# Prompt attention: the value product with keys by queries moving, two heads side by side on halves of TensorE's columns

## Chip, cores and metric

One core of a Trainium2 chip runs the whole program. The metric is device microseconds for one execution. Engines are named as the profile names them: PE (TensorE matmuls), PEld (TensorE weight loads), DVE (VectorE), ACT (ScalarE), POOL (GpSimd), SP (SyncE, which issues most transfers).

## What is computed

One step of a two-layer decoder for a prompt of 1024 tokens and 8 sample tokens. The change lies in the attention of the prompt, of which there are two forms. In the first layer, 8 heads of 64 features in 2 key groups attend to three sets of keys (63 compressed keys, all earlier keys, a window of 512), each with a softmax of its own, and the three outputs are added with gates. In the second layer, 16 heads attend to a window of 128 with a sink term in the softmax's sum. All 16 blocks of 64 keys of this prompt are chosen by the selected branch, so that it is plain causal attention.

```python
def masked_softmax(s, mask):
    s = jnp.where(mask, s.astype(jnp.float32), -jnp.inf)
    m = jnp.max(s, axis=-1, keepdims=True)
    ...
    e = jnp.exp(s - m)
    d = jnp.sum(e, axis=-1, keepdims=True)
    return e / jnp.where(d > 0, d, 1.0)
...
    o_c = jnp.einsum('bgrqn,bngd->bqgrd', p_c.astype(vc.dtype), vc)
...
    o_s = jnp.einsum('bgqrkj,bgqkjd->bqgrd', p_s.astype(v_sel.dtype), v_sel)
...
    o_w = jnp.einsum('bgrqw,bwgd->bqgrd', p_w.astype(vw.dtype), vw)
    return gates[..., 0:1] * o_c + gates[..., 1:2] * o_s + gates[..., 2:3] * o_w
```

## The kernel before

The program is a row of stages, each a block in which every engine has its own instruction list and the engines meet through semaphores. `stage_attend` runs twice: for the first layer (`layer_a`, line 2943) with 8 heads and three branches, and for the second (`layer_c`, line 1494) with 16 heads and one branch, called "swa" in the code. Both run alone: the stages before and after them meet them at barriers.

Inside, the work is a list of tasks (line 1099): query tile i (128 queries, 8 of them), head, branch. Task t goes through a pipeline whose order is written out by hand, one step for each task, and every engine walks the same steps:

- PE forms the scores (line 1285): stationary are the queries, split into a high and a low part (128 rows), moving are the keys. The scores are negated, 128 queries by up to 1024 keys, in two of the eight PSUM banks; two tasks fit. The wait ahead of it is for the exponential of task t-2.
- DVE adds bias or mask and takes the minimum (lines 1341, 1362), which gives the negated maximum `negmax`.
- ACT takes the exponential into `pbuf` (line 1419), three of which are in turn.
- Two steps on, PE transposes the probabilities by 128 columns (line 1303) into one of two banks (4 and 5), four blocks to a group, and ACT and DVE copy the groups in turn into `pt` (line 1196). A bank is used again when the copy of two groups ago is done.
- Three steps on, PE multiplies them with the values (line 1323): stationary is a block of `pt` (128 keys by 128 queries), moving are 65 columns: 64 features and a column of ones, which gives the sum of the row. POOL lays these 65 columns out at the start of the stage (lines 1236 to 1243). All operands are float32, for which the trace shows each product as two passes, each with a weight load and a matmul.
- Two heads of the first layer (6 tasks) or four of the second (4 tasks) make a unit. When its last product is done, DVE takes the sums, their reciprocals, the gates (lines 1379 to 1389) and scales the 128 queries by features in one multiply (lines 1386, 1393). In the first layer POOL then adds the three branches (lines 1260, 1265).
- At the end of a query tile PE transposes the tile's outputs to features by queries (four blocks in the first layer, eight in the second, line 1303 as well), and ACT and DVE copy them into `oT` (line 1192).

ACT also splits the next tile's queries in three casts (lines 1404 to 1406) at the fifth task of a tile.

Of the kernel before, what the change touches and what calls it, by code (L numbers as in the profile page):

```python
# [22 lines left out]
P = 128  # L23
# [1069 lines left out]
def stage_attend(k, qT, n_heads, branches, oT, gates, space, probs_space, prefetch=None):  # L1093


    nc = k.nc
    nb = len(branches)
    per_group = n_heads // G
    tasks = [(i, h, b) for i in range(TT) for h in range(n_heads) for b in range(nb)]
# [7 lines left out]
    feat = n_heads // 2  # L1107
    VW = HD + 1
    widest = 2 * P if swa else TT * P
# [12 lines left out]
    groups, of_step, of_task, of_tile = [], [], {}, {}  # L1122
    for t in range(n_steps):
        mine = []
        if 0 <= t - 2 < n:
            m = len(key_tiles(t - 2))
            for g0 in range(0, m, 4):
                of_task[t - 2] = len(groups)
                mine.append(len(groups))
                groups.append((t - 2, None, g0, min(4, m - g0)))  # L1130
        if t >= 6 and (t - 5) % per_tile == 0:
            i = (t - 5) // per_tile - 1
            for f0 in range(0, feat, 4):
                of_tile[i] = len(groups)
                mine.append(len(groups))
                groups.append((None, i, f0, 4))
        of_step.append(mine)

    with ExitStack() as st:
        btab, pt = space(n_heads, 2 * P), space(2, TT, P)  # L1140
        pbuf, obuf = probs_space(3, widest), probs_space(2, n_heads * HD)
        vbuf = probs_space(TT, nb - 1 if not swa else 1, G, VW)
        vcmp = k.sb(st, "v_cmp", [P, G, VW])
# [5 lines left out]
        tmp = k.sb(st, "scaled", [P, 2, per_unit, HD])  # L1149
        half = k.sb(st, "half_sum", [P, 2, unit_heads, HD])  # L1150
# [11 lines left out]
        s_qh, s_q, s_sin, s_ev, s_half, s_o, s_v, s_v0, s_p0 = (k.sem(x) for x in (  # L1162
            "q_high", "q_split", "sink_in_ready", "heads_scaled", "half_summed", "heads_out", "values_laid",
            "values_zeroed", "probs_zeroed"))
# [10 lines left out]
        def heads_out(unit):  # L1175
            return k.ps[:, 6 + unit % 2, 0:per_unit * VW].rearrange("p (a c) -> p a c", c=VW)

        def unit_out(unit):
            i, u = divmod(unit, units_tile)
            c0 = u * unit_heads * HD  # L1180
            return obuf[:, i % 2, c0:c0 + unit_heads * HD].rearrange("p (h d) -> p h d", d=HD)

        def copy_groups(eng, par, t):
            copy = eng.tensor_copy if par else eng.copy
            for gi in of_step[t]:
                if gi % 2 != par:
                    continue
                task, i, a, m = groups[gi]
                bank = k.ps[:, 4 + gi % 2, 0:m * P]
                eng.wait_ge(s_tr, gi + 1)  # L1190
                if task is None:
                    copy(oT[:, a:a + 4, i * P:(i + 1) * P], bank.rearrange("p (f q) -> p f q", q=P)).then_inc(s_pt[par], 1)
                else:
                    if task >= 2:
                        eng.wait_ge(s_pv, task - 1)
                    copy(pt[:, task % 2, a:a + m, :].rearrange("p a b -> p (a b)"), bank).then_inc(s_pt[par], 1)  # L1196

        with nc.Block() as block:
# [10 lines left out]
            def _(pool):  # L1209
                pool.memset(farmask[:, :], 0.0).then_inc(s_mask0, 1)  # L1210
                pool.memset(cmask[:, :, :], 0.0).then_inc(s_mask0, 1)
                pool.memset(vcmp[:, :, :], 0.0).then_inc(s_v0, 1)
                pool.memset(vbuf[:, :, :, :, HD:VW], 1.0).then_inc(s_v, 1)
# [18 lines left out]
                pool.wait_ge(s_v0, 1)  # L1232
                laid = 1
                for b, br in enumerate(branches):
                    if br["kind"] == "cmp":
                        pool.memset(vcmp[0:NCK, :, HD:VW], 1.0).then_inc(s_v, 1)
                        dst, src = vcmp[0:NCK, :, 0:HD], br["v"].rearrange("p (g d) -> p g d", d=HD)
                        pool.tensor_copy(dst, src).then_inc(s_v, 1)
                        laid += 2
                    else:  # L1240
                        for g in range(G):
                            dst, src = vbuf[:, :, max(0, b - 1), g, 0:HD], br["v"][:, :, g * HD:(g + 1) * HD]
                            pool.tensor_copy(dst, src).then_inc(s_v, 1)
                        laid += G
                pool.wait_ge(s_v, laid)

                for i in range(TT):
# [7 lines left out]
                    for unit in range(i * units_tile, (i + 1) * units_tile):  # L1255
                        parts = tmp[:, unit % 2, :, :].rearrange("p (h b) d -> p h b d", b=nb)
                        pool.wait_ge(s_ev, unit + 1)
                        if unit >= 2:
                            pool.wait_ge(s_o, unit - 1)
                        pool.tensor_tensor(half[:, unit % 2, :, :], parts[:, :, 0, :], parts[:, :, 1, :],  # L1260
                                           ALU.add).then_inc(s_half, 1)
                        if i >= 2 and unit % units_tile == 0:
                            pool.wait_ge(s_tr, of_tile[i - 2] + 1)
                        pool.wait_ge(s_half, unit + 1)
                        pool.tensor_tensor(unit_out(unit), half[:, unit % 2, :, :], parts[:, :, 2, :],
# [3 lines left out]
            def _(pe):  # L1269
                for t in range(n_steps):  # L1270
# [17 lines left out]
                    for gi in of_step[t]:  # L1288
                        task, i, a, m = groups[gi]
# [3 lines left out]
                        if task is None:  # L1293
                            if a == 0:
                                pe.wait_ge(s_ev if swa else s_o, (i + 1) * units_tile)
                            src = obuf[:, i % 2, :]
                        else:
                            pe.wait_ge(s_exp, task + 1)
                            if task < 3:
                                pe.wait_ge(s_p0, 1)  # L1300
# [1770 lines left out]
```

## Time and profile before

| | us |
|---|---|
| median of 3 runs (3383.80 to 3388.50) | 3387.08 |
| profiled execution, its own time | 3384.78 |
| profiled execution, span | 3383.0 |
| first layer's attention, first score to last output copy | 830.6 to 1144.6 |
| second layer's attention, the same | 2300.3 to 2481.7 |
| mean granted clock of TensorE | 0.916 of 2.4 GHz |

The profiled execution's own time is its span and 1.8 us around it. Times inside a profile count from the start of the span. The clock has two levels, 1.2 and 2.4 GHz; a profile shows them as 0.50 and 1.00 of full speed.

### The profile page before, as it was taken

The page shows a single profiled execution, that of the slowest core. Times are in us where ns is not written, and L with a number is a line of the kernel's source. Part 1 is how long each engine was busy: PE and PEld are TensorE (multiplying, and loading weights), DVE is VectorE, ACT ScalarE, POOL GpSimd, SP SyncE. Part 2 cuts the span into 40 slices and gives each one's busy share as a digit, 9 for nine tenths or more (in the row PEclk, how much of TensorE's full clock was granted, in tenths as well). Part 3 has the DMA queues.
Part 4 walks back from the last instruction along what each step waited for, and adds up shares of the span by engine and source line. Part 5 has one row for each costly group of instructions (what it writes and reads, how often), then busy time and mean ns, then how long its engine had stood idle before and what let it go on. Part 6 is the DMA issues. An engine that isn't in the chain of part 4 may idle for free. (4 is left out here: it accounts for less than half of the span.)

```text
span 3383.0 us, 51359 instructions
## 1 busy us (share of the span) xinstructions
PE 3002.4 (89%) x19609; PEld 2852.4 (84%) x19609; DVE 1524.6 (45%) x3275; ACT 960.0 (28%) x1714; POOL 833.7 (25%) x636
## 2 busy tenths in 40 slices
PE   6798888544999979999999999956879999999999
PEld 3797888424999669999999999925869999999998
DVE  4154775362777543441441443175652541341441
ACT  2222444413555323211120223035633211111111
POOL 1312444231211113222222223152203222222121
PEclk7898999755899979999999999967879999999999
DMA  3413544005000431111111111100011111111112
GB/s 104 117 39 92 153 148 123 15 10 160 1 2 1 168 116 45 44 43 50 50 41 52 44 46 48 34 14 26 1 47 45 38 50 50 44 42 52 44 47 74
DMA packets 270295, 195.90 MB, mean 58 GB/s; under 512 B 56596, under 2 KB 260462, under 8 KB 263583
## 3 DMA queue, kind: packets, MB, share of 16 engines
q1 hardware_dynamic: 262486, 143.06, 14.8%
q0 software_dynamic: 6912, 50.33, 4.2%
q8 instruction: 106, 1.74, 0.2%
q14 instruction: 58, 0.48, 0.0%
q10 hardware_dynamic: 733, 0.30, 0.0%
HBM read 173.49 MB, written 24.39 MB: 58 GB/s over the span
## 5 line engine op out<-in xcount | busy, mean ns | idle before, releaser
L556 PE MATMUL ps<-xf_hi,w_hi 128*128 128x344 f32 x2352 | 756.5, 322 | 9.9 <-POOL w_lo L547 9.9
L558 PE MATMUL ps<-xf_hi,w_lo 128*128 128x344 f32 x2352 | 752.9, 320 | 0.0
L557 PE MATMUL ps<-xf_lo,w_hi 128*128 128x344 f32 x2352 | 752.2, 320 | 0.0
L547 POOL TENSOR_TENSOR w_lo<-w_raw,w_hi 128x1024 fp32r<-128x1024 f32 (+1 forms) x162 | 384.9, 2376 | 1476.0 <-ACT w_hi L543 1476.0
L556 PEld LDWEIGHTS ps<-xf_hi,w_hi 128*128 128x128 f32 x2352 | 443.3, 188 | 11.3 <-issue 11.2
L557 PEld LDWEIGHTS ps<-xf_lo,w_hi 128*128 128x128 f32 x2352 | 443.3, 188 | 0.7 <-issue 0.7
L558 PEld LDWEIGHTS ps<-xf_hi,w_lo 128*128 128x128 f32 x2352 | 443.2, 188 | 0.0
L556 PE MATMUL ps<-hid_hi,w_hi 128*128 128x344 f32 x1056 | 339.4, 321 | 0.0
L558 PE MATMUL ps<-hid_hi,w_lo 128*128 128x344 f32 x1056 | 337.6, 320 | 0.0
L557 PE MATMUL ps<-hid_lo,w_hi 128*128 128x344 f32 x1056 | 336.9, 319 | 0.0
L543 ACT CAST w_hi<-w_raw 128x1024 fp32r<-128x1024 f32 (+1 forms) x162 | 165.6, 1022 | 386.6 <-PE ps L558 384.0
L901 DVE TENSOR_TENSOR hbuf<-ps,rstd 128x344 f32<-128x344 f32 x132 | 67.7, 515 | 353.4 <-PE ps L558 353.4
L800 ACT ACTIVATE conv<-conv 128x1032 f32<-128x1032 f32 x44 | 47.0, 1067 | 607.0 <-DVE conv L913 607.0
L556 PEld LDWEIGHTS ps<-hid_hi,w_hi 128*128 128x128 f32 x1056 | 198.6, 188 | 0.5
L558 PEld LDWEIGHTS ps<-hid_hi,w_lo 128*128 128x128 f32 x1056 | 198.5, 188 | 0.0
L557 PEld LDWEIGHTS ps<-hid_lo,w_hi 128*128 128x128 f32 x1056 | 198.3, 188 | 0.0
L959 DVE TENSOR_TENSOR hT<-hT,ps 128x344 f32 x96 | 49.2, 512 | 285.9 <-PE ps L558 285.9
L1970 PE MATMUL ps<-chunksT,w1s 128*128 128x128 f32 x1024 | 143.0, 285 | 14.4 <-ACT chunksT L2098 13.5
L1970 PEld LDWEIGHTS ps<-chunksT,w1s 128*128 128x128 f32 x1024 | 130.9, 200 | 17.8 <-issue 8.9
L1903 POOL COPY grouped<-chunks 128x512 f32<-128x512 f32 x128 | 101.4, 800 | 174.8 <-PE ps L1961 158.7
L922 DVE TENSOR_TENSOR hid_lo<-conv,hid_hi 128x344 f32 (+1 forms) x132 | 99.9, 757 | 97.0 <-ACT hid_hi L804 97.0
L1323 PE MATMUL ps<-kvT,s_space 128*128 128x65 f32 x1056 | 137.6, 275 | 1.1 <-DVE s_space L1196 0.7
(531 smaller groups left out, 5620.5 us busy)
## 6 DMA issues: line engine op xcount, KB each, us to landing
w_raw<-in_ffn_w_up_dram SPq DMA_DIRECT2D x44, 512.0 KB, 3.8
w_raw<-in_ffn_w_gate_dram SPq DMA_DIRECT2D x44, 512.0 KB
w_raw<-in_ffn_w_down_dram SPq DMA_DIRECT2D x32, 448.0 KB, 3.6
w_raw<-in_ffn_w_down_dram SPq DMA_DIRECT2D x16, 512.0 KB, 3.9
w_raw<-in_a_w_in_dram SPq DMA_DIRECT2D x14, 512.0 KB, 4.2
w_raw<-in_c_w_in_dram SPq DMA_DIRECT2D x10, 512.0 KB, 4.0
residual<-hT SPq DMA_DIRECT2D x1, 4128.0 KB
hT<-residual SPq DMA_DIRECT2D x1, 4128.0 KB, 16.7
```

What stands on the lines that cost most here:

```text
L543: act.copy(self.parts.hi[:, slot, 0:kt, :], self.raw[:, slot, 0:kt, :]).then_inc(self.s_hi, 1)
L547: pool.tensor_tensor(self.parts.lo[:, slot, 0:kt, :], self.raw[:, slot, 0:kt, :], self.parts.hi[:, slot, 0:kt, :].bitcast(F32), ALU.subtra ...
L556: pe.matmul(psum, w_hi, x_hi, start=(a == 0), stop=False)
L557: pe.matmul(psum, w_hi, x_lo, start=False, stop=False)
L558: ins = pe.matmul(psum, w_lo, x_hi, start=False, stop=(a == kt - 1))
L800: act.activation(z[:, :], z[:, :], ACT.Gelu_apprx_tanh).then_inc(s_gelu, 1)
L901: dve.tensor_tensor(hb[:, 2 + c * CH:2 + (c + 1) * CH], k.ps[:, c, 0:CH], r[:, chunk(c)], ALU.mult).then_inc(s_free, 1)
L922: dve.tensor_tensor(hid.lo[:, bass.ds(it, 1), chunk(c)], z[:, chunk(c)].unsqueeze(1), hid.hi[:, bass.ds(it, 1), chunk(c)].bitcast(F32), AL ...
L959: dve.tensor_tensor(h, h, k.ps[:, 3 * s + c:3 * s + c + 1, 0:CH], ALU.add).then_inc(s_free, 1)
L1323: ins = pe.matmul(out, pt[:, v % 2, x, :], value, start=(x == 0), stop=(x == len(kts) - 1))
L1903: pool.tensor_copy(R[:, x, :].rearrange("p (s d) -> p s d", d=HD), src[:, x // 2, x % 2]).then_inc(s_r, 1)
L1970: ins = pe.matmul(sums(x)[:, h * P:(h + 1) * P], w1s[:, x // 2, 4 * half + a, :], xT[:, n % NXT, a, :], start=(half == 0 and a == 0), stop ...
```

## The change

The value product is turned round. Stationary are now the 64 columns of the values as they lie in the rows of keys, and moving is the block of `pt` with its 128 queries, so that the output is 64 features by 128 queries. The two heads of a pair (even and odd) have the same values; the even head's output goes to PSUM rows 0 to 63 and the odd head's to rows 64 to 127, that is to the lower and upper half of PE's columns. The tasks are ordered so that the two heads of a pair follow one another for each branch, and the products of both are issued together in every second step. `pt` has four buffers instead of two.

The output now lies as `oT` wants it, so the transposes at the end of a tile and `obuf` go. The column of ones goes, and with it POOL's layout of the values; the sums of the rows are accumulated by ACT with the exponential. The factors (reciprocal of the sum, times the gate) lie with the queries down the rows, and are wanted along the columns: PE spreads them with one product for each task of a unit, stationary the factor repeated to 64 columns, moving the identity. Three blocks of 128 columns in the first layer, two in the second, go through the same two banks and copies as the transposes, and DVE's final multiply takes the output from PSUM and the spread factors from SBUF. In the second layer it writes `oT` itself, in the first POOL's second addition does.

```diff
-    tasks = [(i, h, b) for i in range(TT) for h in range(n_heads) for b in range(nb)]
+    tasks = [(i, 2 * pair + odd, b) for i in range(TT) for pair in range(n_heads // 2) for b in range(nb)
+             for odd in range(2)]
...
+    blocks = per_unit // 2
...
-        if t >= 6 and (t - 5) % per_tile == 0:
-            i = (t - 5) // per_tile - 1
-            for f0 in range(0, feat, 4):
-                of_tile[i] = len(groups)
-                mine.append(len(groups))
-                groups.append((None, i, f0, 4))
+        unit = (t - 3) // per_unit - 1
+        if (t - 3) % per_unit == 0 and 0 <= unit < n_units:
+            mine.append(len(groups))
+            groups.append((None, unit, 0, blocks))
...
+        def factors(unit, slot):
+
+            return fac[:, unit % 2, slot:slot + 1].to_broadcast([P, HD])
+
+        def value(br, kti, g):
+            if br["kind"] == "cmp":
+                return br["v"][:, g * HD:(g + 1) * HD]
+            return br["v"][:, kti, g * HD:(g + 1) * HD]
...
                 if task is None:
-                    copy(oT[:, a:a + 4, i * P:(i + 1) * P], bank.rearrange("p (f q) -> p f q", q=P)).then_inc(s_pt[par], 1)
+                    if unit >= 2:
+                        eng.wait_ge(s_ev, unit - 1)
+                    copy(spread[:, unit % 2, :, :].rearrange("p a q -> p (a q)"), bank).then_inc(s_pt[par], 1)
...
                         if task is None:
-                            if a == 0:
-                                pe.wait_ge(s_ev if swa else s_o, (i + 1) * units_tile)
-                            src = obuf[:, i % 2, :]
...
+                            pe.wait_ge(s_fac, unit + 1)
+                            for x in range(m):
+                                for odd in range(2):
+                                    ins = pe.matmul(bank[odd * HD:(odd + 1) * HD, x * P:(x + 1) * P], factors(unit, 2 * x + odd),
+                                                    k.ident[:, :], start=True, stop=True)
+                            ins.then_inc(s_tr, 1)
+                            continue
...
-                    if 0 <= t - 3 < n:
-                        v = t - 3
...
+                    if 0 <= t - 3 < n and t % 2 == 0:
+                        first = t - 4
...
                         for x, kti in enumerate(kts):
-                            value = vcmp[:, g, :] if width(v) == NCK else vbuf[:, kti, max(0, b - 1), g, :]
-                            ins = pe.matmul(out, pt[:, v % 2, x, :], value, start=(x == 0), stop=(x == len(kts) - 1))
+                            for odd in range(2):
+                                out = heads_out(unit)[odd * HD:(odd + 1) * HD, slot // 2, :]
+                                ins = pe.matmul(out, value(branches[b], kti, g), pt[0:keys, (first + odd) % 4, x, :],
+                                                start=(x == 0), stop=(x == len(kts) - 1))
...
-                    if t >= 4 and (t - 3) % per_unit == 0 and (t - 3) // per_unit <= n_units:
-                        unit = (t - 3) // per_unit - 1
+                    unit = (t - 1) // per_unit - 1
+                    if (t - 1) % per_unit == 0 and 0 <= unit < n_units:
...
-                        dve.wait_ge(s_pv, (unit + 1) * per_unit)
+                        dve.wait_ge(s_exp, (unit + 1) * per_unit)
...
+                    unit = (t - 4) // per_unit - 1
+                    if (t - 4) % per_unit == 0 and 0 <= unit < n_units:
...
+                        dve.wait_ge(s_pv, (unit + 1) * blocks)
...
+                        dve.tensor_tensor(out, heads_out(unit), spread[:, unit % 2, :, :], ALU.mult).then_inc(s_ev, 1)
...
-                        act.activation(pbuf[:, t % 3, 0:width(t)], scores(t), ACT.Exp, scale=-1.0,
-                                       bias=negm[:, unit % 3, slot:slot + 1]).then_inc(s_exp, 1)
+                        if slot == 0 and unit >= 3:
+                            act.wait_ge(s_fac, unit - 2)
+                        act.activation(pbuf[t % 3][:, 0:width(t)], scores(t), ACT.Exp, scale=-1.0,
+                                       bias=negm[:, unit % 3, slot:slot + 1],
+                                       accum_out=sums[:, unit % 3, slot:slot + 1]).then_inc(s_exp, 1)
```

On GpSimd the layout of the values (lines 1213, 1236 to 1243) goes, and its two additions take blocks of 128 queries.

## Rows read from the trace of the kernel before

**Rows 1.** Busy time by stretch, both attention stages: us, engines, then PEclk.

```profile
830.00:870.00 40.00, 36.24 (x176) 35.20 (x176) 18.91 (x98) 20.28 (x56) 11.80 (x19) 0.50 0.30 113
870.00:910.00 40.00, 38.55 (x303) 35.56 (x303) 31.67 (x132) 24.06 (x60) 8.01 (x14) 1.00 0.01 2
...
2298.00:2322.00 24.00, 11.62 (x53) 10.74 (x53) 11.84 (x51) 9.50 (x22) 8.12 (x5) 0.50 0.14 39
```

**Rows 2.** Busy time, one unit each: tiles 0, 1, 6, 7; second layer.

```profile
843.63:849.63 6.00, 6.00 (x32) 5.96 (x32) 3.52 (x19) 2.69 (x9) 0.91 (x2) 0.50 0.01 4
876.40:881.80 5.40, 5.21 (x45) 4.85 (x44) 4.12 (x20) 3.24 (x10) 0.92 (x2) 1.00 0.01 2
...
1055.63:1067.64 12.01, 12.01 (x100) 11.57 (x99) 8.64 (x28) 6.10 (x11) 0.91 (x2) 1.00 0.00 0
1105.60:1118.50 12.90, 12.90 (x107) 12.25 (x105) 9.05 (x27) 6.32 (x11) 0.91 (x2) 1.00 0.00 1
...
2361.42:2365.70 4.28, 4.23 (x37) 3.99 (x36) 3.56 (x14) 2.97 (x8) 0.00 (x0) 1.00 0.00 0
```

**Rows 3.** Groups by line: the value products of both layers.

```profile
L1323 PE MATMUL ps<-kvT,s_space 128*128 128x65 f32 x1056 | 137.6, 275 | 1.1 <-DVE s_space L1196 0.7 <-ACT s_space L1196 0.4
...
L1323 PE MATMUL ps<-probs_space,attend_space 128*128 128x65 f32 x480 | 78.9, 289 | 6.3 <-DVE attend_space L1196 2.9 <-ACT attend_space L1196 2.0
...
L1323 PE MATMUL ps<-v_cmp,s_space 128*128 128x65 f32 x128 | 23.6, 269 | 0.0
```

**Rows 4.** PE in order of time, query tile 6: products of two sizes.

```profile
1054.53 0.34 PE L1323 MATMUL ps<-v_cmp,s_space 128*128 128x65 f32 x2
1054.67 0.47 PE L1285 MATMUL ps<-k_sel_hi,q_split 128*128 128x512 f32 x1
...
1056.12 1.67 PE L1323 MATMUL ps<-kvT,s_space 128*128 128x65 f32 x14
1057.60 0.48 PE L1285 MATMUL ps<-k_win_hi,q_split 128*128 128x512 f32 x1
```

**Rows 5.** PE in order of time, one task of the second layer.

```profile
2361.91 0.36 PE L1285 MATMUL ps<-ck_hi,q_split 128*128 128x256 f32 x1
...
2362.86 0.39 PE L1285 MATMUL ps<-ck_hi,q_split 128*128 128x256 f32 x1
```

**Rows 6.** PE in order of time, 397 us: products on opposite halves.

```profile
397.02 0.50 PE L1970 MATMUL ps<-chunksT,w1s 128*128 128x128 f32 x3
397.45 0.65 PE L2022 MATMUL ps<-hids,w2c 64*64 64x256 f32 x4
398.02 0.54 PE L2026 MATMUL ps<-w2c,hids 64*128 64x64 f32 x3
```

**Rows 7.** PE in order of time: 64-column products, both halves, one half.

```profile
1219.81 0.79 PE L2787 MATMUL ps<-sel_pT,sel_v 128*64 128x4 f32 x12
...
2500.81 1.00 PE L1585 MATMUL ps<-swa_pT,swa_rows 128*64 128x8 f32 x8
```

**Rows 8.** PE in order of time, 1150 to 1182 us: transposes, 64-column products.

```profile
1150.95 0.66 PE L2727 MATMUL ps<-ident,win_rows 128*128 128x128 f32 x4
1151.53 1.07 PE L2731 MATMUL ps<-win_kT,qb 128*64 128x512 f32 x2
1152.54 0.66 PE L2727 MATMUL ps<-ident,win_rows 128*128 128x128 f32 x4
...
1157.89 1.93 PE L2731 MATMUL ps<-win_kT,qb 128*64 128x512 f32 x4
...
1181.61 1.97 PE L2766 MATMUL ps<-ident,sel_rows 128*128 128x128 f32 x16
```

**Rows 9.** PE in order of time: second layer, end of a tile.

```profile
2356.29 1.10 PE L1303 MATMUL ps<-ident,probs_space 128*128 128x128 f32 x8 [2.35 <-ACT attend_space L1196]
```

**Rows 10.** Groups by line, ACT: an accumulator read after an activation.

```profile
L1564 ACT ACTIVATION_READ_ACCUMULATOR swa_p<-swa_sc,swa_small 128x1 f32 x1 | 0.2, 186 | 0.0
```

**Rows 11.** DVE in order of time: a copy of three blocks.

```profile
909.34 0.56 DVE L1196 COPY s_space<-ps 128x384 f32<-128x384 f32 x1
```

More of the change, by code:

```diff
@@ L1106, in stage_attend @@
     units_tile = n_heads // unit_heads
[L1107 to L1109 removed]
+    blocks = per_unit // 2
+    most = 2 if swa else TT
     def key_tiles(t):
@@ L1148, in stage_attend @@
         fac = k.sb(st, "factors", [P, 2, per_unit])
-        tmp = k.sb(st, "scaled", [P, 2, per_unit, HD])
-        half = k.sb(st, "half_sum", [P, 2, unit_heads, HD])
+        tmp = k.sb(st, "scaled", [P, 2, blocks, P])
+        half = k.sb(st, "half_sum", [P, 2, P])
         sin = k.sb(st, "sink_in", [P, 2, per_unit])
@@ L1175, in heads_out @@
         def heads_out(unit):
[L1176 to L1181, printed above, removed]
+            return k.ps[:, 6 + unit % 2, 0:blocks * P].rearrange("p (a q) -> p a q", q=P)
+        def factors(unit, slot):
[4 more added lines that the diff above has]
+            return br["v"][:, kti, g * HD:(g + 1) * HD]
         def copy_groups(eng, par, t):
@@ L1187, in copy_groups @@
                     continue
-                task, i, a, m = groups[gi]
+                task, unit, a, m = groups[gi]
                 bank = k.ps[:, 4 + gi % 2, 0:m * P]
@@ L1259, in _ @@
                             pool.wait_ge(s_o, unit - 1)
[L1260 to L1263, printed above, removed]
+                        pool.tensor_tensor(half[:, unit % 2, :], parts[:, 0, :], parts[:, 1, :], ALU.add).then_inc(s_half, 1)
                         pool.wait_ge(s_half, unit + 1)
-                        pool.tensor_tensor(unit_out(unit), half[:, unit % 2, :, :], parts[:, :, 2, :],
+                        pool.tensor_tensor(oT[:, unit % units_tile, i * P:(i + 1) * P], half[:, unit % 2, :], parts[:, 2, :],
                                            ALU.add).then_inc(s_o, 1)
@@ L1288, in _ @@
                     for gi in of_step[t]:
-                        task, i, a, m = groups[gi]
+                        task, unit, a, m = groups[gi]
                         if gi >= 2:
@@ L1328, in _ @@
                 link = Chain(dve, s_dve)
-                dve.memset(pbuf[:, :, 0:P], 0.0).then_inc(s_p0, 1)
+                for x in range(3):
+                    dve.memset(pbuf[x][:, 0:P], 0.0).then_inc(s_p0, 1)
                 dve.wait_ge(s_mask, 2)
@@ new lines, in _ @@
+                    unit = (t - 4) // per_unit - 1
+                    if (t - 4) % per_unit == 0 and 0 <= unit < n_units:
+                        i, u = divmod(unit, units_tile)
+                        dve.wait_ge(s_pv, (unit + 1) * blocks)
+                        group = next(gi for gi, x in enumerate(groups) if x[1] == unit)
+                        dve.wait_ge(s_pt[group % 2], group // 2 + 1)
+                        if swa:
+                            out = oT[:, u * blocks:(u + 1) * blocks, i * P:(i + 1) * P]
+                        else:
```

92 lines of the change are left out of this document (36 added, 56 removed).

## Prediction

> **What bounds the kernel now.** I read the busy time by stretch first, then single units, then PE in order of time. In the first layer's attention PE is busy nearly throughout, also in tile 0, where its clock stands at the low level; in the second layer's first tile it is low too, and PE waits at the start [rows 1]. One unit of query tile 6 takes 12.01 us, all of it PE's, with DVE busy for 8.64 and ACT for 6.10; in tile 1 it is 5.40 with 5.21 of PE. A unit of the second layer takes 4.28 us, PE 4.23, DVE 3.56, ACT 2.97 [rows 2]. A busy PE may hide waits, so I test it with sums. A clean task of the second layer takes 0.95 us from its first score to the next task's [rows 5], four of them 3.8; so PE is the bound there with some 0.48 us a unit to spare, and in the first layer it is the bound with next to nothing to spare. The sum below is therefore made on PE.
>
> The value products are the 1,664 passes of line 1323 (1,056, 128 and 480) [rows 3], two for each key tile and head. A product of 7 key tiles (14 passes) takes 1.48 us until the next score starts, one of one tile 0.14 [rows 4]: 0.223 us for each further tile, and 0.083 less than that for the first. For two heads and K key tiles each, that is 0.447 K - 0.167.
>
> **The change, part by part.** *A pass of the new product* streams 128 columns. Transposes stream as many: 16 take 1.97 us and 4 take 0.66, so 0.109 each; 512 columns of a 64-column product cost (1.93 - 1.07)/2 = 0.43 a pass, a quarter of it 0.108 [rows 8]. I take 0.11.
>
> *Do the two halves run side by side?* No product before has this very form. At 397 us two products for opposite halves, four passes of 256 columns, leave PE to the next line after 0.57 us [rows 6]; one after the other they would need four times half of 0.43, 0.86. With 128 rows, 12 passes that alternate between halves take 0.79 us, 0.066 each, and 8 on one half 1.00, 0.125 each, both at the clock's low level [rows 7]. So yes: two passes for the price of one, and a key tile of two heads costs 0.22 us instead of 0.447. The other end, no overlap, is 0.44.
>
> *What going from 128 columns to 64 and back costs.* Around 1151 us four transposes and two 64-column passes repeat every 1.59 us (1152.54 - 1150.95). Their own time is 4 x 0.109 + 2 x 0.43 = 1.30; the rest, 0.29, is one entry and one return [rows 8]. At 397 us the last 128-column pass starts at 397.24 (three from 397.02, 0.11 apart) and the next at 398.02: 0.78, of which 0.11 is its own and 0.43 the two pairs of passes, leaves 0.24 [rows 6]. In the present kernel the same places cost nothing beyond the passes [rows 4]. I take 0.29, as it was measured between transposes and products like these; bounds 0.22 and 0.30. The step order puts such a block once in each pair of heads and branch, and once more for the spread factors, which fall in odd steps and so never beside a product: 4 blocks in a unit of the first layer, 3 in one of the second, 224 in all.
>
> The Trainium skill (TensorEngine Tiling, Tiling Modes, Key Properties) says that a change of tiling mode drains the engine, and gives no price; the 0.29 agrees with it. The same page (When to Use Tiling, with Theoretical Speedup) counts this swap with column tiling as up to twice as fast; by that factor alone, without the drain, the time would be the 3,338 us of the first rival.
>
> *First layer, a unit.* Three products: 3 x 0.29 + 0.22 K against 0.447 K - 3 x 0.167, with K the sum over the branches: +1.37 - 0.227 K. Spread: 12 passes in 6 pairs, 0.29 + 6 x 0.11 = +0.95. Together +2.32 - 0.227 K. K is 1 + (i+1) + min(i+1, 5): 3, 5, 7, 9, 11, 12, 13, 14 for the eight tiles, 74 in all. Tile 1 loses 1.2 us a unit, tile 7 gains 0.9; four units a tile: 4 x (8 x 2.32 - 74 x 0.227) = **+7.0**. Tile 0 runs at half the clock [rows 1], so its 1.64 counts twice: **+6.6**.
>
> *Second layer, a unit* (two pairs, K = 2 each): 2 x (0.457 - 0.454) for the products, nothing gained; spread 8 passes in 4 pairs, 0.29 + 0.44 = 0.73. 28 units x 0.74 = **+20.6**; the 4 of tile 0 have K = 1 and half the clock, 2 x 1.19 each: **+9.5**.
>
> *Removed:* 32 and 64 output transposes x 0.109 = **-10.5**; eight of them stand in a row at the end of a tile, 1.10 us [rows 9]. Their copies and POOL's layout of the values lay beside PE.
>
> *Work that I cost at nothing.* ACT reads its accumulator after each exponential: nearest row 0.186 us [rows 10], 320 times, 60 us. A unit of the second layer goes from 2.97 to 3.7 of 4.3, one of tile 6 from 6.1 to 7.2 of 12 [rows 2]: hidden under PE. If ACT were the bound, all 24 us of the second layer would show. The copies of the spread factors (0.56 for three blocks [rows 11]) fall half on DVE, half on ACT: some 0.2 us a unit more on DVE in the second layer, 3.8 of 4.3. The final multiply has the shape that it had. PE's wait for the factors follows DVE's work by two steps.
>
> *Idle time and new waits.* The 0.48 us to spare in the second layer's unit can take up between none and all of its extra; I take half, 28 x 0.24 = **-7**. Against that the pairing lets DVE do two long reductions in a row, and its copies, for which PE's transposes wait, come behind them in DVE's list, while the long products of PE that used to stand between fall only in every second step. In tiles 4 to 7 this could cost 0 to 1 us a unit; in tiles 1 to 3 PE has some 0.2 us a unit to give [rows 2]. I put the two against each other, at nothing.
>
> Sum: 7.0 + 6.6 + 20.6 + 9.5 - 10.5 - 7 = **+26 us** on the execution's own 3,384.8: **3,411 us** (the median of the runs is 2.3 us higher than that execution, which is left aside).
>
> **Rivals.**
> 1. *The return to 128 columns is hidden, and the halved product comes through.* Without the 0.29 the 224 blocks (and 28 of the first tiles once more) give back 73 us: 3,338. It decides from a price below 0.19 us a block; between there and 0 the kernel is faster. For it: long streams follow in every block. Against it: two places, with streams of 512 and 256 columns, show 0.24 and 0.29 in the same clock state. This is also what the page's factor would give. Chance 0.13.
> 2. *Idle time takes up the extra, and the clock rises in the first tiles.* All 0.48 us in the second layer (-7 more), 0.2 us in each of the twelve units of tiles 1 to 3 (5.40 less 5.21, -2), and the first tiles at the full clock, as both halves stream at once (-6.6 and half of 9.5): 3,391, no change that can be measured. For it: DVE and ACT have room in every unit. Against it: PE's shares in [rows 2]. Chance 0.20.
> 3. *The halves don't overlap* when both stream 128 rows at length. 296 + 120 key tiles x 0.22 and the spread 32 x (0.66 + 0.44) more: +127, 3,538. Only the short streams of [rows 7] had 128 rows. Chance 0.06.
> 4. *DVE's order becomes the bound*: 0.5 us a unit in the 24 units from tile 2 on, 3,423. It lies in my range and is part of the forecast.
>
> **The numbers.** The forecast, with rival 4 and the lower block price of 0.22 (252 x 0.07 = -18, 3,393), has 0.58 and lies between 3,393 and 3,440. Rival 2 has 0.20, 1 has 0.13, 3 has 0.06; 0.03 is for what I don't see. Left out of the range may be rival 3 and most of rival 1, so 3,376 to 3,443. A difference of 0.2%, about 7 us, is what a measurement of this kernel can tell from none. Faster: rival 1 and a third of rival 2, 0.20. Same: the rest of rival 2 and a little of the forecast, 0.17. Slower: 0.63.
>
> **What would show it.** In the new trace: starts of the products' passes in pairs some ns apart, pairs 0.11 us apart (if singly, rival 3); 0.2 us from the last transpose to the first pass of a block, and 0.2 us from the last pair to the next score; a unit of tile 1 longer by about 1 us, of tile 7 shorter by up to 0.9; a unit of the second layer at 4.6 to 5.0 us; 320 accumulator reads of 0.19 us that nobody waits for. The prediction is wrong if blocks return without a gap, if PE waits for DVE's copies by more than 1 us a unit, or if the clock in the steady tiles falls.

## Result and profile after

The changed kernel takes 3407.31 us (median of 5 runs, 3404.51 to 3414.67) against 3387.08, a ratio of 1.0064 with a 95% interval from 1.0049 to 1.0079: 20 us slower, where 26 were forecast. The profiled execution has a span of 3408.2 us for 3383.0. The first layer's attention goes from 832.6 to 1161.95 us, 329.4 for 314.0 (+15.4; forecast +10.1), the second layer's from 2319.3 to 2505.35, 186.0 for 181.4 (+4.6; forecast +16.1). The other 5 us of the profiled pair lie outside these two stretches: 2.0 ahead of the first, 1.7 between them and 1.5 behind the second. So the total came out near the forecast, but from other places.

One unit each of the changed kernel, from one final multiply on DVE to the next, busy time: tiles 0, 1, 5 and 7 of the first layer, two successive units of the second (to be held against [rows 2]; columns as in [rows 1]):

```profile
848.20:855.84 7.64, 7.64 (x44) 5.46 (x42) 3.69 (x19) 3.06 (x15) 0.91 (x2) 0.50 0.01 3
884.67:891.26 6.59, 6.23 (x59) 4.43 (x56) 4.38 (x23) 4.12 (x17) 0.91 (x2) 1.00 0.02 4
1040.42:1051.67 11.25, 10.94 (x108) 9.06 (x106) 7.62 (x28) 7.31 (x19) 0.92 (x2) 1.00 0.01 2
1113.41:1125.72 12.31, 12.05 (x116) 9.63 (x115) 8.48 (x29) 7.37 (x19) 0.91 (x2) 1.00 0.01 2
2390.41:2395.33 4.92, 4.63 (x48) 3.35 (x44) 3.73 (x17) 3.23 (x13) 0.00 (x0) 1.00 0.00 0
2395.33:2399.42 4.09, 4.08 (x42) 3.05 (x40) 3.43 (x16) 3.34 (x12) 0.00 (x0) 1.00 0.00 0
```

Tile 0's unit went from 6.00 to 7.64, still at the low clock. In the second layer, between tile changes, units of 4.1 (3.95 to 4.39) and 4.93 us now alternate, where before they took 4.30. PE has gaps in the first layer that it didn't have.

PE in order of time, a task with spread and one with value product of the second layer, and the long value product of tile 6:

```profile
1067.48 1.75 PE L1315 MATMUL ps<-kvT,kvrows 128*64 128x128 f32 x28
1069.15 0.30 PE L1275 MATMUL ps<-k_cmp_hi,q_split 128*128 128x64 f32 x1
...
2388.56 0.38 PE L1296 MATMUL ps<-ident,probs_space 128*128 128x128 f32 x2
2388.87 0.66 PE L1287 MATMUL ps<-ident,factors 128*64 128x128 f32 x8
2389.46 0.39 PE L1275 MATMUL ps<-ck_hi,q_split 128*128 128x256 f32 x1
2389.68 0.28 PE L1275 MATMUL ps<-ck_lo,q_split 128*128 128x256 f32 x1
2389.80 0.38 PE L1296 MATMUL ps<-ident,attend_space 128*128 128x128 f32 x2
2390.11 0.66 PE L1315 MATMUL ps<-probs_space,ckvrows 128*64 128x128 f32 x8
2390.70 0.38 PE L1275 MATMUL ps<-ck_hi,q_split 128*128 128x256 f32 x1
```

28 passes of two heads take 1.67 us (1069.15 - 1067.48), where one head's 14 took 1.48 [rows 4]: the halves run side by side. A block costs 0.31 - 0.22 = 0.09 us between the transposes and its first pass, and 0.59 - 4 x 0.109 = 0.15 more up to the next score: 0.245, for the 0.29 that I took.

ACT's accumulator reads of the changed kernel, groups by line (two of four), then what PE waited for from 866 to 1190 us, by line (us in total, times, longest):

```profile
L1424 ACT ACTIVATION_READ_ACCUMULATOR s_space<-ps,negmax 128x1 f32 x128 | 25.4, 199 | 0.0
L1424 ACT ACTIVATION_READ_ACCUMULATOR attend_space<-ps,negmax 128x1 f32 x86 | 16.7, 195 | 0.0
```

```profile
PE ps L1296 <- DVE kvT L1205: 8.3, 8, 1.2
PE ps L1296 <- ACT kvT L1205: 4.3, 6, 1.3
PE ps L1275 <- ACT s_space L1424: 3.6, 3, 1.6
```

The old kernel's first layer has some 2 us of such waits between 870 and 1140 us, those of the value product included; here the three lines are 16, and 19 with the value product's. Where ACT ends them, at a tile's end, the rows in order of time are these (first layer, then second):

```profile
1062.84 0.60 ACT L1407 CAST q_split<-qT 64x512 fp32r<-64x512 f32 x1
1063.47 0.62 ACT L1408 CAST q_split<-qT 64x512 fp32r<-64x512 f32 x1
1064.12 0.61 ACT L1409 CAST q_high_odd<-qT 64x512 fp32r<-64x512 f32 x1
1064.75 0.59 ACT L1205 COPY kvT<-ps 128x512 f32<-128x512 f32 x1
...
1065.39 0.98 PE L1296 MATMUL ps<-ident,s_space 128*128 128x128 f32 x7 [1.29 <-ACT kvT L1205]
...
2377.01 1.03 ACT L1407 CAST q_split<-cqT 64x1024 fp32r<-64x1024 f32 x1
...
2379.13 1.04 ACT L1409 CAST q_high_odd<-cqT 64x1024 fp32r<-64x1024 f32 x1
...
2381.21 0.39 PE L1275 MATMUL ps<-ck_hi,q_split 128*128 128x256 f32 x1 [2.69 <-ACT attend_space L1424]
...
2382.73 2.35 POOL L1234 TENSOR_TENSOR q_split<-cqT,q_high_odd 64x1024 fp32r<-64x1024 f32 x1
...
2383.58 1.52 DVE L1362 TENSOR_TENSOR sink_in<-psink,negmax 128x4 f32<-128x4 f32 x1
...
2385.49 0.44 PE L1296 MATMUL ps<-ident,probs_space 128*128 128x128 f32 x2 [1.29 <-DVE probs_space L1205]
```

ACT's three casts of the next tile's queries stand in a row; the copy and the exponential that PE needs come behind them. This is a suspect that the prediction doesn't have.

### The profile page after: what moved, and what is told of

It reads as the page before. It is cut to its first block and busy times, and to the rows that moved or that the text cites. A ratio compares the mean times of both kernels' runs of the same rounds, so it can differ in the third digit from the quotient of the medians.

```text
span 3408.2 us, 53017 instructions
## 1 busy us (share of the span) xinstructions
PE 3004.7 (88%) x20153; PEld 2772.8 (81%) x20153; DVE 1526.3 (45%) x3299; ACT 993.8 (29%) x2054; POOL 824.6 (24%) x624
## 5 line engine op out<-in xcount | busy, mean ns | idle before, releaser
L359 PE MATMUL ps<-xa_hi,w_hi 128*128 128x344 f32 (+1 forms) x360 | 118.0, 328 | 23.2 <-POOL w_lo L407 19.2
```

The costliest lines, as they stand in the source:

```text
L359: ins = pe.matmul(psum, w(a), x(a), start=(a == 0 and n == 0), stop=(a == kt - 1 and n == 2))
```

## Experiments

The theory at this point: the change costs what PE's passes and blocks add up to, and besides new waits for copies and casts, because a step in two has no value product left to cover them. The rivals: PE isn't the bound, so its sum says little; DVE's order makes the waits; ACT's reads do. Each run is compared with the kernel before on the same chip; the changed kernel stands at 1.0064.

**1. The spread right behind the value product** (one change to the halves less in each unit)

```diff
-        unit = (t - 3) // per_unit - 1
-        if (t - 3) % per_unit == 0 and 0 <= unit < n_units:
+        unit = (t - 4) // per_unit - 1
+        if (t - 4) % per_unit == 0 and 0 <= unit < n_units:
             mine.append(len(groups))
             groups.append((None, unit, 0, blocks))
```

with PE's spread products moved behind the value product of the step, and DVE's final multiply to the step after.

> The spread products are issued right behind the value product of the even steps, where the halves are in use already, so each unit has one change to the halves and back less (32 + 32 changes); DVE's final multiply comes one step later. In the trace of the changed kernel such a change costs 0.245 us beside the passes. Theory 1 (each change costs this on PE, at half clock twice): 28 x 0.245 + 4 x 0.49 = 8.8 us less in the first layer; in the second layer between 0 and 8.8, because its units (4.32 before and after on average) also wait for copies; together 9 to 18 us faster than the changed kernel, about 3393. Rival (the gaps are the start of a burst of weight loads and would stand between product and spread as well, or the units wait for copies anyway): within 3 us of the changed kernel, about 3407.

3436.22 us, ratio 1.0131 [1.0115, 1.0146]: 23 us slower than the changed kernel. Both theories missed. In order of time, PE and then DVE of this kernel, second layer:

```profile
2436.34 0.66 PE L1309 MATMUL ps<-probs_space,ckvrows 128*64 128x128 f32 x8 [0.16 <-issue]
2436.80 0.64 PE L1322 MATMUL ps<-ident,factors 128*64 128x128 f32 x8
2437.36 0.39 PE L1275 MATMUL ps<-ck_hi,q_split 128*128 128x256 f32 x1
...
2437.47 0.42 DVE L1201 COPY probs_space<-ps 128x256 f32<-128x256 f32 x1 [0.77 <-PE ps L1322]
```

On PE the price of a change is confirmed: both blocks take 1.02 us instead of 2 x 0.59, and the second begins with the first one's pitch. But behind the long block without scores DVE stands idle (0.77 us here), and three units of tile 4 grew from 33.94 to 36.28 us. I read this as the loop through the engines losing what PE saves, because the scores come late for DVE and ACT; no run tests this apart.

**2 and 3. DVE's copies ahead of its reductions.** Run 2: in all odd steps, PE transposing before the scores as well; run 3: DVE alone, odd steps of tiles 4 to 7 alone. Run 2's edit on PE, then run 3's on DVE:

```diff
                 for t in range(n_steps):
+                    if t % 2 == 0:
+                        score(t)
...
+                    if t % 2:
+                        score(t)
                     if 0 <= t - 3 < n and t % 2 == 0:
```

```diff
+                def copy_first(t):
+                    return not swa and t < n and tasks[t][0] >= 4 and t % 2 == 1
+
                 for t in range(n_steps):
+                    if copy_first(t):
+                        copy_groups(dve, 1, t)
...
-                    copy_groups(dve, 1, t)
+                    if not copy_first(t):
+                        copy_groups(dve, 1, t)
```

> In odd steps (the ones without a value product) PE transposes before it forms the scores, and DVE copies the transposes before it takes the minimum. Theory 1 (in tiles 4 to 7 PE waits because DVE's copy stands in its list behind the reductions of the odd step): units of tiles 4 to 7, 11.3, 11.7, 12.2 and 12.6 us in the changed kernel, become 0.4 to 0.8 shorter, 6 to 12 us faster in all, about 3398. Rival (the waits at the copies come from ACT, whose casts and exponentials are late, or PE's own passes fill the unit): no change within 3 us, or slower, since the scores of the odd step come later and DVE and ACT with them.

> Tiles 4 to 7 of the first layer alone, odd steps alone: DVE copies the transposed blocks before it takes the minimum of the step's scores (PE's order stays, unlike in the run in which PE transposed first). Theory 1 (the even step's transposes wait for a copy that stands behind the odd step's reductions; the minimum of an odd step can be late, since the long value product follows): the three inner units of tiles 4 to 7, together 33.94, 35.04, 36.58 and 34.62 us in the changed kernel, become 1 to 2.3 us shorter each; 4 to 10 us faster than the changed kernel. Rival (the path of scores, minimum and exponential sets these units too): no change or slower by up to 15 us.

Run 2: 3446.19 us, 1.0169 [1.0153, 1.0186]; run 3: 3422.62 us, 1.0102 [1.0084, 1.0120]. The theory fell twice. What PE waited for in run 3, same stretch as above:

```profile
PE ps L1275 <- ACT s_space L1430: 12.7, 13, 1.6
PE ps L1296 <- ACT kvT L1205: 5.4, 6, 1.5
...
PE ps L1296 <- DVE kvT L1205: 3.1, 8, 0.5
```

The wait for DVE's copies does fall, from 8.3 to 3.1 us, but the wait of the scores for the exponential rises from 3.6 to 12.7: the minimum that now comes later is the more urgent of the two. The three inner units of a tile (those between its four final multiplies) grew by 0.7 to 1.0 us together in tiles 4 to 6 and stayed in tile 7; most of the layer's 11 us of loss stands at the tile changes, where ACT's casts are. The same order with the casts apart was not run.

**4. ACT's three casts in three steps**

```diff
-                    if t < n and t % per_tile == 4 and tasks[t][0] + 1 < TT:
-                        split_queries(tasks[t][0] + 1)
+                    if t < n and t % per_tile in (4, 6, 8) and tasks[t][0] + 1 < TT:
+                        if t % per_tile == 4:
+                            casts = split_queries(tasks[t][0] + 1)
+                        next(casts)
```

> ACT's three casts of the next tile's queries (0.6 us each in the first layer, 1.04 in the second) are issued in three steps, two apart, in place of one after the other. Theory 1 (PE waits at a tile's end because ACT's copy of a transposed group stands behind the three casts): each of the 14 tile changes becomes shorter, by about 1 us in the first layer (one wait of 1.29 there) and 1 to 2.5 us in the second, where the changed kernel has waits of 2.7 and 2.9 us; 12 to 25 us faster than the changed kernel. Rival (what is late at a tile's end is POOL's low part of the queries, which now starts 4 steps later): no change, or up to 20 us slower.

3389.01 us, 1.0001 [0.9992, 1.0010]: 21 us faster than the changed kernel (0.0063 x 3388), as fast as the kernel before. PE's waits for ACT's copies in the first layer fall from 4.3 to 1.3 us, and the tile changes there from 12.66, 12.26, 12.65 and 13.13 us to 10.58, 11.03, 11.26 and 11.73. In the second layer a tile takes 20.3 us for 21.9. PE's waits for ACT's copies in the first layer, this run:

```profile
PE ps L1296 <- ACT kvT L1205: 1.3, 5, 0.3
```

The clock of the second layer, changed kernel and then this one:

```profile
2406.00:2429.00 23.00, 20.02 (x166) 14.75 (x168) 15.56 (x62) 15.63 (x49) 5.69 (x3) 0.87 0.00 1
2429.00:2452.00 23.00, 20.02 (x166) 14.52 (x162) 14.54 (x59) 15.63 (x49) 4.67 (x2) 0.88 0.00 1
```

```profile
2400.00:2450.00 50.00, 45.04 (x406) 31.94 (x402) 39.29 (x148) 38.86 (x123) 9.44 (x4) 1.00 0.01 2
```

PE's longest wait for an exponential at the tile changes falls from 2.7 to 0.8 us, and the drops to the low clock (0.50 of full speed for a part of a stretch makes 0.87) are gone. The clock isn't all of it: one tile's length at the full clock throughout, changed kernel and then this one, differs by 1.6 us:

```profile
2377.50:2399.40 21.90, 17.61 (x166) 12.75 (x164) 15.82 (x59) 15.82 (x50) 4.71 (x2) 1.00 0.01 1
```

```profile
2405.10:2425.40 20.30, 18.03 (x163) 12.77 (x160) 15.95 (x59) 15.41 (x51) 4.72 (x2) 1.00 0.00 1
```

**5. The same in the kernel before**

> The kernel before with ACT's three casts issued in steps 4, 6 and 8 of a tile in place of all in step 4. Theory 1 (in the first layer the old order covers the casts with the long products of every step, the new one, with a product in every second step, doesn't): first layer within 4 us of before's 310.5; in the second layer, where a tile change costs 8.4 to 9.7 us against a unit's 4.3, 14 to 28 us less, as in the changed kernel. In all 14 to 30 us faster than before, about 3365, and so the difference that the change itself makes, both with casts apart, is +15 to +30. Rival (casts in a row harm the new order alone, in both layers): within 4 us of before, and the change with casts apart is then no loss.

3383.85 us, 0.9981 [0.9965, 0.9997], about 6 us faster than before, where 14 to 30 were forecast. In the first layer the tile changes stay as they were (8.48, 11.65, 11.70, 12.30 and 13.79 us from tile 2 on, for 8.38, 11.54, 11.63, 12.26 and 13.79): there the old order pays nothing for the casts in a row. In the second a tile takes 20.3 us, as in run 4, where the clock holds; in other tiles it still drops and they take up to 23.6. Two stretches of this run:

```profile
2380.00:2400.00 20.00, 17.31 (x135) 15.44 (x135) 16.04 (x57) 13.60 (x33) 4.70 (x2) 1.00 0.00 1
2410.00:2430.00 20.00, 17.66 (x117) 16.45 (x117) 15.01 (x54) 11.62 (x28) 4.71 (x2) 0.83 0.00 1
```

With the casts apart in both, the change costs 1.0001 - 0.9981 = 0.20%, some 7 us, with an uncertainty nearly as large (the two intervals together 0.18%); of the 0.64% that it costs as it stands (22 us by the ratio), the other 15 us are the casts. This split depends on the clock. Run 5's executions go with their mean granted clock: the five at 0.917 and 0.918 took 3371.55 to 3381.55 us (middle one 3379.41), the four at 0.912 and 0.913 took 3390.55 to 3393.80, and the profiled one is among these four. Run 4's eleven all have 0.916 to 0.918, and its nine at 0.917 and 0.918 took 3387.22 to 3393.43 (middle one 3389.00). At the same clock, chosen afterwards and on two chips, the change with the casts apart thus costs nearer 10 us than 7, and the casts' part is nearer 12 than 15.

**6. Two heads one after the other in the value product**

```diff
-                        for x, kti in enumerate(kts):
-                            for odd in range(2):
+                        for odd in range(2):
+                            for x, kti in enumerate(kts):
```

> The value product of a pair is issued head by head (all passes for the lower half, then all for the upper) in place of pass by pass in turn. Theory 1 (two passes run side by side only when they stand next to each other in PE's list): every key tile of a pair costs 0.22 us more, 296 + 120 of them, about 91 us slower than the changed kernel, 3498, less where a unit had idle time. Rival (a pass with 64 stationary columns costs half a pass by itself, whichever half it goes to): no change, 3407.

3447.83 us, 1.0173 [1.0157, 1.0188], 37 us slower than the changed kernel: neither 91 nor 0. PE in order of time, seven key tiles a head and then two, then the passes in two stretches of the former (a pass that lies across a limit counts in both):

```profile
1086.70 2.89 PE L1315 MATMUL ps<-kvT,kvrows 128*64 128x128 f32 x28
1089.52 0.30 PE L1275 MATMUL ps<-k_cmp_hi,q_split 128*128 128x64 f32 x1
...
2457.22 0.66 PE L1315 MATMUL ps<-probs_space,ckvrows 128*64 128x128 f32 x8
2457.82 0.39 PE L1275 MATMUL ps<-ck_hi,q_split 128*128 128x256 f32 x1
```

```profile
1086.80:1087.80 1.00, 1.00 (x10) 1.00 0.00 0
1087.80:1088.20 0.40, 0.40 (x9) 1.00 0.00 0
```

Eight passes, four of each head, still take 0.60 us. Of 28, the first ten start singly, then both halves run for a short time. In the single records the upper half's first pass starts at 1087.845, with three of the lower half's 14 still to start; so it is in all 47 products of 6 to 16 passes a head that the trace shows apart. PE looks three passes ahead in its list, and starts a pass for the other half before them. So the overlap is what the long products live on (2.82 us for 1.67), and the interleaved order matters only beyond four passes a head. Added up from the records of both kernels, the products of more than four passes a head take some 34 us longer here, and the first layer grew by 36: the partial overlap accounts for the 37 us. The Trainium skill (TensorE: Matmul & The Clock Gate, Part 3: Packing small matmuls — row/col tiling, The mechanism) has products start and end strictly in the order of the list; these records differ, and they decide.

**7. Without the row sums on ACT**

```diff
-                                       bias=negm[:, unit % 3, slot:slot + 1],
-                                       accum_out=sums[:, unit % 3, slot:slot + 1]).then_inc(s_exp, 1)
+                                       bias=negm[:, unit % 3, slot:slot + 1]).then_inc(s_exp, 1)
```

> The changed kernel without the accumulation of the rows' sums on ACT (the sums are set to one, so the division by them is left out). Theory 1 (the 320 accumulator reads of 0.19 us lie beside PE's work): 0 to 5 us faster than the changed kernel, the rest at tile changes where ACT is late. Rival (ACT's list is on the path of scores, minimum, exponential and next scores, so that each read lengthens a step): 20 to 45 us faster, units of the second layer under 4.0.

3409.85 us, 1.0068 [1.0054, 1.0082]: no difference from the changed kernel that the runs can tell, as forecast.

**8. Without the spread**

```diff
-            mine.append(len(groups))
-            groups.append((None, unit, 0, blocks))
+            pass
```

> The changed kernel without the spread products and their copies (the outputs are multiplied by one, so the division and the gates are left out). Theory 1 (PE is the bound, a spread block costs 0.90 us in the first layer, 0.68 in the second, twice that in the first tiles): 28 x 0.90 + 4 x 1.8 = 32 us in the first layer; in the second up to 19 + 5, of which the units' waits for copies leave a third to none: 32 to 50 us faster than the changed kernel. Rival (in the second layer, and in the first layer's tiles 4 to 7, the path of scores, minimum, exponential and copy sets the time): under 15 us.

3392.77 us, 1.0019 [1.0010, 1.0029]: 15 us faster than the changed kernel, so the rival is nearer. In the first layer 15.4 us go (327.8 to 312.4 from the first score to the last multiply): 7.7 of them in tile 0, 0.6 to 1.1 us for each inner unit of tiles 4 to 7, and nothing in tiles 1 to 3; some of it comes back at longer tile changes (82.1 us for 79.7). In the second layer 4.7 us go, nearly all in its first tile. The layer's total says less than its units, because without the spread the clock drops more there: 0.84 to 0.92 in stretches of 22 us from 2340 to 2473 us, for 0.87 to 1.00 in the changed kernel from 2360 us on. A unit of the second layer without the spread, at the full clock:

```profile
2391.51:2395.93 4.42, 3.71 (x36) 2.80 (x34) 3.29 (x17) 2.78 (x11) 0.00 (x0) 1.00 0.00 0
```

4.42 us with PE busy for 3.71: with the spread two such units take 4.92 + 4.09, 4.5 each. So it isn't PE's sum that sets them; what does, this run doesn't show.

**9. The spread at full width in the first layer** (POOL copies the six factors to 6 x 64 columns, three products take the place of six, without a change to the halves)

```diff
+                                if not swa:
+                                    both = wide[:, unit % 2, 2 * x:2 * x + 2, :].rearrange("p a d -> p (a d)")
+                                    ins = pe.matmul(bank[:, x * P:(x + 1) * P], both, k.ident[:, :], start=True, stop=True)
+                                    continue
```

> In the first layer the stationary of a spread product is both heads' factors side by side, 128 columns (POOL copies the six factors to 6 x 64 columns), so that three products of full width take the place of six on halves; the second layer is as in the changed kernel. Theory 1 (on PE a change to the halves and back costs 0.245 us, and PE is the bound of the first layer): 28 x 0.245 + 4 x 0.49 = 8.8 us faster than the changed kernel. Rival (what PE saves comes back as a wait for DVE's and ACT's copies, as when the spread was put behind the value product): within 3 us of the changed kernel, or slower by POOL's copy.

3405.21 us, 1.0055 [1.0040, 1.0070]. Against the changed kernel this isn't a difference that the runs can tell. In the profile the first layer is 6.7 us shorter (321.1 for 327.8): three units of tiles 0 to 5 by 0.4 to 1.4 us, those of tiles 6 and 7 longer by 0.2 to 0.4. Inconclusive in the time; by the profile PE's saving arrives in part.

**10 and 11. Four score buffers of one bank**, casts apart, in the changed kernel and in the one before

```diff
+            if one_bank(t):
+                return k.ps[:, t % 4, 0:w]
...
+                        if one_bank(t):
+                            if t >= 4:
+                                pe.wait_ge(s_exp, t - 3)
```

> The changed kernel with casts apart, and besides with four score buffers of one bank each where a task has at most 512 keys (tiles 0 to 3 of the first layer, all of the second), so that scores wait for the exponential of four tasks ago, not two. Theory 1 (with two buffers the path of scores, minimum, exponential and next scores holds these units at some 1.05 us a task, whatever PE has to do up to there; behind it stands PE's own sum, 4.23 us a unit of the second layer now): second layer's unit 4.25 to 4.3 for 4.32 (with casts apart 5.02), tiles 1 to 3 of the first layer 0.2 to 0.5 us a unit shorter; 3 to 10 us faster than the changed kernel with casts apart. Rival (not the score buffers but the copies of the transposes hold the units): within 3 us of it, in both forms.

> The kernel before with casts apart and the same four score buffers. Theory 1 (its unit of the second layer has a PE sum of 3.6 to 3.8 us and is held at 4.30 by the same path; the change filled this gap): units 3.7 to 3.95, 28 x 0.35 to 0.6 = 10 to 17 us faster than the kernel before with casts apart, so that the change costs more here than between the two kernels with two buffers: the spread's 0.62 us a unit then shows. Rival (copies of the transposes hold the units): within 3 us of the kernel before with casts apart.

3386.49 us, 0.9993 [0.9982, 1.0003], and 3383.60 us, 0.9988 [0.9977, 0.9999]. Against run 4 and run 5 these are 3 us less and 2 us more, inside the intervals. The changed kernel's units stay (4.07 and 4.9 alternating where no casts stand), so the score buffers don't hold them. The old kernel's undisturbed units go from 4.30 to 4.07, less than I expected, and nothing of it reaches the time: in its profile the clock drops at more of the tile changes than in run 5's. One stretch of run 11:

```profile
2380.00:2400.00 20.00, 17.59 (x116) 16.38 (x117) 14.89 (x53) 12.25 (x29) 2.25 (x2) 0.83 0.00 1
```

**12. Old form in the first layer, new in the second**, casts apart, four score buffers, and in the second layer the engines of the copies fixed:

```diff
-            copy = eng.tensor_copy if par else eng.copy
+            copy = eng.tensor_copy if par != swa else eng.copy
```

> The old form in the first layer, the new form in the second, both with casts apart and four score buffers. Besides, in the second layer the spread's two blocks are two groups, so that a unit has six copies and not five and their order of engines no longer alternates: ACT copies the transposes of odd steps, DVE those of even steps (units of the changed kernel alternate between 4.08 and 4.92 us by who copies the odd step's). Theory 1 (the first layer pays for the new form, the second has idle time for the spread; the slow units are those in which DVE's copy of the odd step stands behind its reduction): first layer near 308 us as in the kernel before with four score buffers, second layer's units all near 4.1, its stage 162 to 167 us for 169.9; 3374 to 3380. Rival (the alternation has another cause, such as the spread's copy itself): units stay at a mean of 4.5, stage 170 or longer, 3380 or more.

3395.71 us, 1.0013 [1.0000, 1.0026]: a miss. The units no longer alternate, but the undisturbed ones all take 4.65. Had DVE's copy of the odd step alone made units slow, all would now take 4.1. But the run also splits the spread's copy in two, so it doesn't say what the cause is. No version tried beats the kernel before by more than 0.2%; the fastest two are the old form with the casts apart, runs 5 and 11.

## Why the prediction was right, and where it was not

- *Pass and halves:* right. 0.109 us a pass, two at once, also for 28 passes; rival 3 is out. Run 6 prices the loss of the overlap.
- *The price of a block:* 0.245 us for 0.29, inside the bounds; over the 252 blocks that the prediction counts this alone is 11 us less. Rival 1 (no gap on the return) is out.
- *Tile 0 of the first layer* (1.64 x 2 a unit, 13.1 us in all): 7.8 found, from the first score to its last unit. Run 8 takes all of it away with the spread (13.01 + 18.73 us for 13.08 + 18.52 before), so the products' part of the term, 5.5 us, was too large; why they cost next to nothing here stays open.
- *Units of the first layer:* tile 1 is longer by 0.6 us a unit (forecast 1.2), tile 7 shorter by 0.3 (forecast up to 0.9). Tiles 4 to 6 are longer by 0.6, 0.3 and 0.1 us where the passes alone gave 0.2 to 0.6 less. That is the wait that I had put at "0 to 1 us a unit" and then set against idle time at nothing: it was there. PE's eight waits of 0.8 to 1.2 us for DVE's copies all stand in the 16 units of tiles 4 to 7, 8.3 us or 0.5 us a unit, the rate of rival 4. Run 3 bears out where they come from (they fall to 3.1 us with the copies first), but the remedy made things worse in runs 2 and 3, so DVE's order of copies and reductions isn't by itself what sets the time. What the units of tiles 4 to 7 wait for in the end stays open; run 8 shows only that PE's load is part of it.
- *Second layer* (20.6 for the spread, less 7 for idle time): wrong. The step that failed is "I take half" of the idle time, and behind it the premise that PE is the bound there: inner units grew by 0.2 us at most where 0.74 less 0.24 was forecast, and run 8 shows that outside the first tile a unit is less than 0.1 us shorter without the spread's 0.68 us of PE. Rival 2 had this part right, taking all of the idle time. What sets these units stays open: four score buffers shorten the old kernel's (run 11) and not the new one's (run 10). The first tile's +9.5 came out at 4.8 from the first score to its last unit, 4.2 of it the spread (run 8).
- *Output transposes* (-10.5): between tiles they were worth nothing. The tile changes got no shorter, 59.2 for 59.4 us in the second layer and 79.7 for 74.6 in the first; only behind the last tile of each layer some 2 us go. The eight transposes of [rows 9] stood behind a wait of 2.35 us for ACT; without them PE waits 2.69 there.
- *The casts:* not in the prediction at all. Runs 4 and 5 show that setting them apart is worth some 21 us in the new order and 6 in the old, the latter with the clock's scatter in it. In the first layer the old order loses nothing to them and the new one 7.9 us (327.8 to 319.9 from the first score to the last multiply); that the product in every step covered them is my reading of it.
- *ACT's reads* at nothing: right (run 7).

So +26 was near +20 by luck. The second layer's cost was put 11.5 us too high (16.1 for 4.6) and the first layer's 5.3 too low (10.1 for 15.4), where the missing casts alone are 7.9; and 5 of the profiled pair's 25 us lie outside both layers' attention. What the 25 us are made of in fact: about 12.6 in the two first tiles at the low clock (7.8 and 4.8, nearly all of it the spread), 7.9 for the casts in the first layer, 5 outside; the other terms come to about nothing together.

## What to carry to other kernels

Before a sum of PE's passes is used as the time, look at what a unit does when work is taken from PE: a unit of the second layer takes 4.4 to 4.5 us here with the spread's 0.68 us of PE and without it. When an order is changed so that the bounding engine's long pieces come in fewer, longer blocks, look for the bursts on other engines that the old pieces covered; spreading three casts over three steps was worth as much as the whole change had cost. A long block saves switches and still lost here (run 1). Where the granted clock moves between executions of one kernel, compare executions at the same clock before a price of some us is believed (run 5).

## Hardware behaviour that I had not expected

- PE starts passes for one half of its columns ahead of up to three earlier ones in its list that are for the other half (run 6, 47 products).
- The clock rises from the low level at different times in the first layer although PE is busy throughout: at about 870 us in the kernel before, and in run 5 not before 888. That execution's first three units of tile 1 took 22.23 us for 16.58, 5.6 us more. These are two kernels that differ in ACT's casts; run 12, with the casts apart, has the late rise as well, and run 11, with the same casts, an early one. Such scatter limits what the runs can tell here. The rows, kernel before and then run 5:

```profile
870.00:888.00 18.00, 17.23 (x137) 15.87 (x137) 14.12 (x65) 10.93 (x31) 2.73 (x6) 1.00 0.01 1
```

```profile
871.00:888.00 17.00, 17.00 (x83) 16.99 (x83) 9.24 (x38) 6.19 (x17) 3.57 (x6) 0.50 0.01 1
```

- While POOL subtracts (2382.73 to 2385.08), DVE's addition of 128 x 4 elements, 0.16 us elsewhere, takes 1.52 and ends with POOL's (2383.58 + 1.52 = 2385.10); PE then waits 1.29 us for the copy behind it. The Trainium skill (SBUF — State Buffer, Who interferes with whom) says that a DVE operation with two inputs in SBUF contends with a GpSimd operation that reads SBUF; the trace agrees. The kernel before has it as well (1.99 us for the longest of these additions).
